# Unread products on TensorE in four waits of a hybrid decoder step

## The diff under test

TensorE gets 20 more products of 128x128 by 128x512. Their stationary operand is the unit matrix `ident`, their moving operand a part of `x1`, and nothing reads the bank that they write. Two stand before the last tile's turn, six after the last router, three between the third `find` and the first `turn` of a pass, and nine before the tail.

```diff
+            def keep_busy(spare, times):
+
+                for _ in range(times):
+                    mm(spare[:, :], ident, x1[:, 0, 0:512], start=True, stop=True)
+
             mixed_samples()
             for step in OUT_SEQ:
                 kind, i = step[:2], int(step[2])
+                if step == "hT3":
+                    wait_emptied(pe, job("rl", 3) + 2 - 8)
+                    keep_busy(bank(job("rl", 3) + 2), 2)
                 if kind == "hT":
                     turn_tokens(i)
...
+            keep_busy(bank(job("rl", 3) + 2), 6)
             pe.wait_ge(mask_ready, 1)
             n, bk = open_job("pos")
...
                 for c in range(3):
                     find(p, c)
+                keep_busy(banks[6], 3)
                 turn(p, 0)
...
+            keep_busy(banks[2], 9)
             for i, (t0, rows) in enumerate(TILES):
                 pe.wait_ge(dg_ready, 2 * i + 2)
                 pe.wait_ge(y_in[i], 16)
```

## The computation

```python
x = x + gt1 * (merged @ w_out)                      # 512 prompt and 32 sample tokens of 1024
h = _rmsnorm(x, norm2_g) * (1 + sc2) + sh2
# _moe(h): the router picks one group of experts and two experts in it for every token
...
for e in range(N_EXPERTS):                          # 32 experts, 1024 -> 2 x 256 -> 1024
    he = jax.nn.silu(t @ w_gate[e]) * (t @ w_up[e])
    out = out + combine[:, e:e + 1] * (he @ w_down[e]).astype(f32)
x = x + gt2 * _moe(h, ...)
y = _rmsnorm(x, final_norm_g)
```

## The kernel as it stood

| | before |
|---|---|
| time, median of 3 runs (lowest to highest) | 662.49 us (652.0 to 662.91) |
| the profiled execution's own time | 654.28 us |
| its span | 652.5 us |
| its mean granted TensorE clock | 0.914 of full speed |
| TensorE matmul busy | 519.0 us (80%) |
| VectorE busy | 268.3 us (41%) |
| data moved | 168.96 MB, mean 259 GB/s |
| data rate from 380 to 585 us | 376 to 419 GB/s in all but the first two slices of 16.3 us |

### Profiler output for the unedited kernel

The page is one execution under the profiler, slowest core; times in us unless marked ns, Lnnn a source line. Parts: engine busy times, 40 slices in busy tenths (PEclk is TensorE's granted clock), DMA queues, the critical chain, the costliest instruction groups (busy, mean ns, idle before and its releaser), DMA issues.

```text
span 652.5 us, 8666 instructions
## 1 busy us (share of the span) xinstructions
PE 519.0 (80%) x3412; PEld 311.5 (48%) x3412; DVE 268.3 (41%) x603; ACT 111.7 (17%) x205; POOL 81.9 (13%) x117
## 2 busy tenths in 40 slices
PE   0658999988999979999933999977787878768291
PEld 0546898867788856445532344333232323223040
DVE  6429928894163351574555222222121202111246
ACT  4502171110000343222212001010000001000012
POOL 4020003000011320210012021111111111100001
PEclk9977999999999979999955899999797979979786
DMA  8995037757598878010196499999999999994343
GB/s 293 331 303 224 1 131 74 256 200 303 177 248 30 224 288 341 0 41 32 38 383 258 161 396 414 414 416 417 417 416 416 419 412 416 415 416 201 119 181 137
DMA packets 33545, 168.96 MB, mean 259 GB/s; under 512 B 6572, under 2 KB 8828, under 8 KB 22160
## 3 DMA queue, kind: packets, MB, share of 16 engines
q1 hardware_dynamic: 26128, 150.69, 62.7%
q0 software_dynamic: 7376, 17.71, 8.9%
HBM read 161.89 MB, written 13.18 MB: 268 GB/s over the span
## 4 chain that ended last, share of the span: by engine, by line
PE 49%; DMA 26%; SPq 11%; DVE 8%; issue 2%; POOL 1%; ACT 1%; DVEq 0%; POOLq 0%; ACTq 0%
DMA arena<-in_w_ada 11%; PE bank L1400 11%; DMA arena<-in_w_exp 10%; PE bank L1646 10%; PE bank L1537 7%; SPq L425 6%; SPq L417 5%; PE bank L1675 4%; PE bank L1384 3%; DMA arena<-in_w_in 3%; PE bank L1528 2%; PE bank L1702 2%; DVE arena L859 1%; PE bank L1629 1%; PE bank L1578 1%
## 5 line engine op out<-in xcount | busy, mean ns | idle before, releaser
L1646 PE MATMUL bank<-arena 128*64 128x512 f32 x512 | 126.2, 649 | 31.7 <-DMA arena<-in_w_exp 30.6
L1400 PE MATMUL bank<-arena 128*128 128x272 f32 x512 | 122.3, 400 | 3.9 <-DMA arena<-in_w_in 3.9
L1400 PEld LDWEIGHTS bank<-arena 128*128 128x128 f32 x512 | 98.0, 193 | 25.9 <-DMA arena<-in_w_in 4.2
L859 DVE TENSOR_TENSOR arena<-arena 128x16 f32<-128x16 f32 (+12 forms) x196 | 93.7, 478 | 23.6 <-ACT arena L728 13.7
L1646 PEld LDWEIGHTS bank<-arena 128*64 128x64 f32 x512 | 43.3, 149 | 113.3 <-issue 99.7
L1675 PE MATMUL bank<-arena 128*64 128x512 f32 x256 | 58.5, 597 | 11.8 <-DVE arena L1283 11.8
L1275 DVE TENSOR_TENSOR arena<-arena,bank 128x256 f32<-128x256 f32 x16 | 6.7, 422 | 142.6 <-ACT arena L814 142.6
L1537 PE MATMUL bank<-arena 128*128 128x512 f32 x128 | 56.7, 596 | 0.0
L1384 PE MATMUL bank<-arena 128*32 128x128 f32 x768 | 28.2, 310 | 34.0 <-DMA arena<-in_w_ada 31.5
L591 POOL DMA_INDIRECT expert_rows<-arena x16 | 16.1, 1009 | 219.9 <-DVE arena L1291 205.1
L1384 PEld LDWEIGHTS bank<-arena 128*32 128x32 f32 x768 | 24.8, 126 | 37.9 <-issue 23.2
(11 more groups left out here) (180 smaller groups left out, 446.7 us busy)
## 6 DMA issues: line engine op xcount, KB each, us to landing
arena<-in_w_exp SPq DMA_DIRECT2D x64, 1024.0 KB, 22.9
arena<-in_w_exp SPq DMA_DIRECT2D x64, 512.0 KB, 19.4
arena<-in_w_ada SPq DMA_DIRECT2D x12, 2048.0 KB, 9.0
arena<-in_w_in SPq DMA_DIRECT2D x4, 2048.0 KB, 12.0
arena<-in_w_out SPq DMA_DIRECT2D x2, 2048.0 KB, 16.6
arena<-expert_rows SPq DMA_DIRECT2D x4, 1024.0 KB, 8.2
arena<-in_x_prompt SPq DMA_DIRECT2D x4, 512.0 KB, 7.6
arena<-in_x_prompt POOLq DMA_DIRECT2D x4, 512.0 KB, 12.4
```

The costliest lines, as they stand in the source:

```text
L859: link(V.tensor_tensor(out, a, b, op))
L1400: ins = mm(bk[:, 0:HTOK], w[:, k, P * f:P * (f + 1)], hT[:, k, HTOK * h:HTOK * (h + 1)], start=(k == 0), stop=(k == KT - 1))
L1646: ins = mm(out[CAP * e:CAP * (e + 1), :], x[:, 4 * h + kk, CAP * e:CAP * (e + 1)], slot[(2 * c + e) % NSLOT][h][:, kk, :], start=(h == 0 a ...
```

## On the chip

The edit saved 0.85% of the run time.

| | before | after |
|---|---|---|
| median of 20 executions (lowest to highest) | 657.6 us (652.0 to 662.91) | 650.79 us (648.6 to 655.84) |
| ratio to before (95% interval) | | 0.9915 (0.9891 to 0.9939) |
| the profiled execution's own time, its span | 654.28, 652.5 us | 649.82, 648.0 us |
| mean granted clock | 0.914 | 0.936 |

The change makes the kernel 0.85% faster, about 5.6 us of 657.6. The single executions of one kernel lie up to 11 us apart, so where the time went is read inside the traces, from a common mark. There is one trace of each kernel, so a difference between two traces also holds what changes from execution to execution.

The account below looks back on a forecast made before the run. TensorE was taken to be on the chain of waits at half clock. Gains of 2.8 + 0.9 + 2.65 - 1.5, about 4.9 us, plus 2.5 in the tail, made 7.4: from 654.3 to about 647, stated as 648, range 642 to 657.

Parts of the forecast that it names:

- Two fillers hold the clock for the last tile's turn and router: Before the last tile's turn: two fillers (1.7 us) fit into 3.40 us and should hold the clock, gaining 2.8 us.
- The forecast gain of 2.8 us: Last tile: turn falls from 1.97 to about 1.0 us, router from 3.60 to 1.8, together 2.8.
- Six fit into 7.42 us, at full clock: After the last router: six fillers, 5.1 us, fit into the 7.42 us wait.
- Three start slow and cost about 1.5 us: Behind the finds: three fillers probably start slow, up to 5 us against 3.03 idle, eating about 1.5 us.
- The first turn and pair gain 0.9 and 2.65 us: Experts' start: the first turn (1.94 us) and first pair run fast, worth 0.9 and 2.65 us.
- About 4.9 us by the first pair: From the last tile's turn to the first expert pair: 2.8 + 0.9 + 2.65 - 1.5, about 4.9 us.
- the first step: Last tile's turn and router: two fillers should hold the clock, gaining 2.8 us together.
- The gain stays, as the weights' stream starts with the first pair's end: After the first pair: the 4.9 us should stay, as the weights' stream starts there and runs without a gap.
- The tail gains up to 3 us, counted as 2.5: Tail: nine fillers (7.7 us) fit into 10.37 us; VectorE starts about 3 us earlier, counted as 2.5.
- The sum of 7.4 us: Whole kernel: about 4.9 us by the first pair plus 2.5 in the tail, 7.4 us in all.
- The predicted 648 us: Whole kernel: 654.3 us falls to about 647, stated as 648 because two of three executions were longer; range 642 to 657.

## Afterwards

### Why the prediction was right, and where it was not

The main cause of the outcome is TensorE's clock in two places, from the last tile's turn to the first pair of experts and in the tail. The fillers give TensorE work in its waits, and the work behind them runs at 2.4 GHz and not 1.2 GHz. With the same twenty instructions cut to one column each, the gain was gone: ratio 0.9979 (0.9943 to 1.0016). From a common mark, the start of the last 24 records of the output projection, it was then 340.22 us to the end, where the kernel before took 340.24 and the changed kernel 332.21. Of these 8.03 us, 4.90 are won up to the last pair of experts and 2.90 behind the first tail product; the other 0.23 lie between.

Point by point:

- **Two fillers hold the clock for the last tile's turn and router: this step failed.** The prediction had them run 1.7 us at full clock and keep it. The clock fell to 0.50 at about 329.9 us, as they began, and they took 3.66 us. They brought it back by 333.4 us, when VectorE was just done (333.36 us) with the tile that the turn waits for, and so cost nothing. The forecast gain of 2.8 us came out at 2.42, for another reason than the one given, so that the number came near is luck. With these two left out, the turn and router took 1.97 and 3.60 us again, the counting of places started as late as before (31.34 us from the mark), and the median was 653.45 us, where the kernel before had 656.28 beside it.
- **Six fit into 7.42 us, at full clock: right that they fit.** They took 5.40 us and left 2.19. The full clock was not sure: in a kernel that leaves out only the three fillers further on, and so runs the same instructions up to there, it fell once more ahead of them, and they took 6.91 us and left 0.71.
- **Three start slow and cost about 1.5 us: right that they start slow.** They took 5.07 us. From the third list of tokens (`find`) to the first turn of gathered tokens it was 5.26 us in place of 3.46, so the turn came 1.8 us later. With these three left out it was 3.95 us, and the turn ran at half clock.
- **The first turn and pair gain 0.9 and 2.65 us: right.** They gained 0.90 (1.94 to 1.04) and 2.63 (9.72 to 7.09). The 9.72 is one trace's; the same product behind the same slow turn took 8.50 to 9.76 us in others.
- **About 4.9 us by the first pair: 4.19 measured.** 0.4 is missing in the first step and 0.3 in the delay of the first turn. For that delay the sum lacked a term: the gather of the tokens itself took 5.5 us from issue to landing, and 4.1 in the kernel before. It took 4.6 with the three fillers left out, and 3.9 with the two ahead of the last tile's turn left out, where the three ran beside it but the routing was as late as before. That it runs beside more of the weights' transfers when the routing is done earlier is argued from this, not tested.
- **The gain stays, as the weights' stream starts with the first pair's end: right.** 4.19 us at the second turn are 4.90 at the last pair, and the first reload of weights was issued 0.10 us after the end of the first pair's product in every trace. In the traces of the kernels with a part of the change, 1.1 to 2.0 us at the second turn were 1.7 to 2.3 at the last pair, and with one column it was 0 and 0.1.
- **The tail gains up to 3 us, counted as 2.5: right.** 29.64 us from the first tail product to the end in place of 32.54. With the nine tail products alone it was 29.65, so this part needs nothing of the middle.

The sum of 7.4 us compares with 8.03 in this pair of traces, 6.8 between the medians (657.6 - 650.79) and 5.6 by the ratio. The predicted 648 us lies 2.8 under the 650.79 measured, because it was counted from one execution of 654.3 us, and the median of the kernel before is 657.6. How executions of one kernel come to differ was not tried. In the six traces the mark stood between 312.3 and 318.7 us, and 6.0 of these 6.5 us were there by the start of one long product that all kernels share, at 186.2 to 192.2 us, so a good part of such differences lies ahead of the change.

### What to carry to other kernels

Filling a wait of TensorE with unread products paid here because the work behind the wait was on the chain and ran at half clock. Count each filler at the clock at which it will start, and compare with the wait: at half clock the filler of this kernel is 1.7 us. With three of them in a wait of about 3.5 us the next work came 1.3 us later than without, which was still worth it inside the traces, because the turn and product behind them took 1.04 and 7.09 us and not 1.94 and 9.45; the times of the whole kernel do not tell the two apart. Ask also what the earlier start will meet: here the gather came to run beside other transfers and took longer. To learn whether such a gain is the clock's, shrink the fillers to one column and leave them in place.

### What was not expected of the hardware

The clock can fall right behind work, and not only in a wait. Before it fell at 329.9 us in the changed kernel, TensorE had done, from 326.18 us on, eight turns of 128 columns (1.04 us), a wait of 0.84 us and the router's 16 records of 36 columns (1.96 us); the fillers began only as it fell. With the full fillers of 512 columns behind it, 2.23 us of waiting in the tail left it at 1.00.

The moment at which the clock changes is not fixed by the program. Three kernels have no fillers between the last-but-one router and the last tile's turn, and so run the same instructions there. From the common mark the clock fell in them after 16.6 us (the kernel before), 14.0 us (only the nine fillers before the tail) and 14.4 us (the two fillers ahead of the last turn left out). The first pair's product took 9.72, 8.50 and 9.76 us in three kernels that run it behind the same slow turn: the kernel before, the one with only the nine fillers before the tail and the one whose fillers have one column. The Trainium skill, page "TensorE: Matmul & The Clock Gate", section "What's actually happening", says that the turning point varies from run to run with how the work lies to a watch that runs freely; these numbers fit that, over single traces of different kernels.

Some of the later pairs also run slow behind a short wait for weights, in every trace: 4 of the 15 later products took 9.2 to 10.0 us and not 7.1 in the kernel before, and 7 took 8.8 to 9.5 in the changed one. The granted clock behind one such wait of 2.10 us was 0.61 (561.38 to 564 us after the change), and behind one of 3.76 us it stayed 1.00 (562.95 to 566 us before). This did not keep the gain from the last pair, which waits for its weights. In one of the six traces, with only the nine fillers before the tail, the last pair itself was hit, and 3.4 us were lost.
